# Applying a norm's gain to the weights instead of the activations in the first layer of a two-layer decoder step

**Profiler page.** One profiled execution on the slowest core, in us unless ns is written; L12 is line 12 of the kernel. 1 busy time (PEld: TensorE's weight loads), 2 busy tenths in 40 slices (PEclk: granted clock), 3 DMA queues, 4 the chain that ended last, 5 costly groups with the idle time before them and its releaser, 6 DMA issues.

```text
span 3190.2 us, 50357 instructions
## 1 busy us (share of the span) xinstructions
PE 2826.0 (89%) x17686; PEld 2725.6 (85%) x17686; DVE 1177.4 (37%) x2805; ACT 712.4 (22%) x1671; POOL 1342.1 (42%) x2013
## 2 busy tenths in 40 slices
PE   3999999999979999589999999999999802699994
PEld 3999999999979999488899889988988802699993
DVE  8344355433550000655541553455155401100006
ACT  4023212221140101223221322233133201110103
POOL 1244354443533333774556455554645400133323
PEclk7999999999989999899999999999999955799996
DMA  8221121211132222721111111111211111322227
GB/s 247 81 67 59 43 63 59 63 43 59 56 133 73 66 75 67 293 92 38 51 47 52 47 44 58 46 44 41 65 38 50 42 52 43 124 69 70 73 101 244
DMA packets 302784, 245.38 MB, mean 77 GB/s; under 512 B 11978, under 2 KB 279466, under 8 KB 301515
## 3 DMA queue, kind: packets, MB, share of 16 engines
q1 hardware_dynamic: 250684, 180.38, 17.9%
q10 hardware_dynamic: 51944, 63.03, 5.7%
HBM read 184.54 MB, written 63.15 MB: 78 GB/s over the span
## 4 chain that ended last, share of the span: by engine, by line
PE 81%; DVE 8%; SPq 6%; issue 2%; ACT 1%; DMA 1%; DVEq 0%; POOL 0%; ACTq 0%; POOLq 0%
PE ps L498 71%; SPq L355 6%; PE ps L535 3%; PE ps L590 2%; PE ps L616 2%; PE ps L603 2%; DVE xsp L1042 1%; DVE xsp L1244 1%; ACT pt L926 1%; DVE xsp L1107 1%; DVE xsp L1038 1%; DVE rstd L1215 1%; DMA vc<-out_sample_v 0%; PE ps L637 0%; PE ps L706 0%
## 5 line engine op out<-in xcount | busy, mean ns | idle before, releaser
L498 PE MATMUL ps<-xsp,wsp 128*128 128x344 f32 x14976 | 2422.9, 322 | 86.8 <-DVE mx L1264 24.3
L498 PEld LDWEIGHTS ps<-xsp,wsp 128*128 128x128 f32 x14976 | 2367.2, 189 | 130.4 <-issue 63.4
L397 POOL CAST wsp<-raw 128x512 fp32r<-128x512 f32 x272 | 219.1, 806 | 1178.9 <-PE ps L498 1048.1
L402 POOL TENSOR_SCALAR raw<-raw,prm 128x128 f32<-128x128 f32 x640 | 242.5, 396 | 475.7 <-PE ps L498 475.7
L399 POOL TENSOR_TENSOR wsp<-raw,wsp 128x512 fp32r<-128x512 f32 x272 | 400.0, 1470 | 50.4 <-POOL wsp L397 50.4
L1202 DVE TENSOR_TENSOR acc<-acc,stg 128x1032 f32<-128x1032 f32 x32 | 39.5, 1236 | 666.7 <-ACT stg L848 666.7
L409 POOL TENSOR_TENSOR wsp<-raw,wsp 128x512 fp32r<-128x512 f32 x160 | 220.5, 1378 | 29.4 <-POOL wsp L406 29.4
L406 POOL TENSOR_SCALAR wsp<-raw 128x128 fp32r<-128x128 f32 x640 | 184.1, 314 | 32.4 <-POOL raw L402 32.4
L847 ACT ACTIVATE stg<-ps 128x344 f32<-128x344 f32 x96 | 45.4, 473 | 641.3 <-PE ps L498 641.3
L913 ACT ACTIVATE mx<-mx 128x2 f32<-128x2 f32 x128 | 26.3, 206 | 442.6 <-DVE mx L1270 442.6
L916 ACT ACTIVATE pp<-pp,mx 128x256 f32<-128x256 f32 (+1 forms) x256 | 123.5, 484 | 0.0
(11 more groups left out here) (193 smaller groups left out, 2064.0 us busy)
## 6 DMA issues: line engine op xcount, KB each, us to landing
raw<-in_a_w_in SPq DMA_DIRECT2D x128, 256.0 KB, 2.8
raw<-in_b_w_qg SPq DMA_DIRECT2D x128, 256.0 KB, 2.8
o_t<-stg ACTq DMA_DIRECT2D x32, 516.0 KB, 3.6
xsp<-o_t SPq DMA_DIRECT2D x8, 2064.0 KB, 12.9
raw<-in_a_w_out SPq DMA_DIRECT2D x64, 256.0 KB, 2.7
raw<-in_b_w_out SPq DMA_DIRECT2D x64, 256.0 KB, 2.7
xsp<-x_t SPq DMA_DIRECT2D x7, 2064.0 KB, 17.1
x_t<-stg ACTq DMA_DIRECT2D x16, 516.0 KB, 2.8
```

What stands on the lines that cost most here:

```text
L397: pool.tensor_copy(hi, w).then_inc(S["w_hi"], 1)
L402: op = pool.tensor_scalar(w[:, k], w[:, k], prm[:, k0 + k, gain:gain + 1], 1.0, ALU.mult, ALU.mult)
L498: op = pe.matmul(ps[:, b0 + g, 0:TG], wsp[:, slots[j], wh, k, :], xsp[:, kk, xh, grp(g)], start=(j == 0 and k == 0 and n == 0), stop=(j == ...
```

**Old kernel.**

- device time, median of 3 runs: 3192.12 us (3189.97 to 3195.25)
- profiled execution, its own time: 3192.12 us
- span of the profile: 3190.2 us
- TensorE matmul busy: 2826.0 us (89%)
- VectorE busy: 1177.4 us (37%)
- ScalarE busy: 712.4 us (22%)
- GpSimd busy: 1342.1 us (42%)
- TensorE's share of the chain that ended last: 81%
- 486 projection matmuls in an iteration of layer A, in that chain: 76.32 us, 157 ns each
- DMA, mean over the span: 77 GB/s

**Task.**

```python
def rmsnorm(x, g):
    xf = x.astype(jnp.float32)
    y = xf * lax.rsqrt(jnp.mean(xf * xf, axis=-1, keepdims=True) + RMS_EPS) * g.astype(jnp.float32)
    return y.astype(x.dtype)

def rglru_layer(x, conv_prev, h0, g_pre, g_post, w_in, ...):
    xn = rmsnorm(x, g_pre)
    u, gate = jnp.split(xn @ w_in, 2, axis=-1)      # (1032 x 2048) @ (2048 x 4096)
    ...                                             # conv, block gates w_r and w_i, scan
    out = y @ w_out
    return x + rmsnorm(out, g_post), new_conv, h[:, -1]
```

**Change tried.** The gain of layer A's pre-norm is no longer multiplied into the input strips but into the weight quarters of `w_in`, where GpSimd splits them. The strips' high part becomes a plain copy, and the sixteen low-part instructions of a strip become one subtraction. The quarters of `w_in` (not those of `w_r`, `w_i` and `w_out`) take the branch of `split` with the gain: four `tensor_scalar` over the raw quarter, four more for the high part, then the subtraction. The counter `w_gained` starts 128 higher for layer B.

```diff
@@ GpSimd, layer A
             for c in range(3):
                 for j in range(NQ):
-                    split(j, i * (4 if j < 2 else 5) + c + 1, i * 16 + c * NQ + j - NQ, n + c * NQ + j + 1, None, 0,
-                          also=(i * 12) if c == 0 and j < 2 else None)
+                    split(j, i * (4 if j < 2 else 5) + c + 1, i * 16 + c * NQ + j - NQ, n + c * NQ + j + 1, R_GPRE, j * QK,
+                          also=(i * 12) if c == 0 and j < 2 else None, gained=i * 16 + c * NQ + j + 1)
             for slot in range(2):
                 split(slot, i * 4 + 4, i * 16 + 8 + slot, n + 12 + slot + 1, None, 0)
             for j in range(NQ):
-                split(G1_SLOTS[j], i * 5 + 4 + j // 2, i * 16 + 10 + j, n + 14 + j + 1, None, 0)
+                split(G1_SLOTS[j], i * 5 + 4 + j // 2, i * 16 + 10 + j, n + 14 + j + 1, R_GPRE, j * QK, gained=i * 16 + 12 + j + 1)
@@ GpSimd, layer B
                     split(j, i * NBC + c + 1 + loads[j], i * 40 + c * NQ + j - NQ + Q_B, i * 40 + c * NQ + j + 1 + W_B,
-                          R_GKV if c < 2 else R_BPRE, j * QK, gained=i * 40 + c * NQ + j + 1)
+                          R_GKV if c < 2 else R_BPRE, j * QK, gained=16 * A_ITERS + i * 40 + c * NQ + j + 1)
@@ VectorE, start
             dve.wait_ge(S["x_staged"], (n + 1) * NQ)
-            dve.tensor_tensor(xsp[:, :, 0, cols], st[:, n % 2, :, 0:w], prm[:, :, R_GPRE:R_GPRE + 1].to_broadcast([P, KT, w]), ALU.mult)\
-                .then_inc(S["x_hi"], 1)
+            dve.tensor_copy(xsp[:, :, 0, cols], st[:, n % 2, :, 0:w]).then_inc(S["x_hi"], 1)
             dve.wait_ge(S["x_hi"], n + 1)
-            for k in range(KT):
-                op = dve.scalar_tensor_tensor(out=xsp[:, k, 1, cols], in0=st[:, n % 2, k, 0:w], scalar=prm[:, k, R_GPRE:R_GPRE + 1],
-                                              in1=xsp[:, k, 0, cols].bitcast(F32), op0=ALU.mult, op1=ALU.subtract)
-            op.then_inc(S["x_lo"], 1)
+            dve.tensor_tensor(xsp[:, :, 1, cols], st[:, n % 2, :, 0:w], xsp[:, :, 0, cols].bitcast(F32), ALU.subtract)\
+                .then_inc(S["x_lo"], 1)
```

**Predicted.** The prediction took VectorE's strip preparation to bound the start, and the turns to be the tight place for GpSimd. It summed 3192 - 16 (start) + 4 (seven turns) = 3180 us, between 3171 and 3189.

**Outcome.** The edit cost 1.7% of the run time.

| | before | after |
|---|---|---|
| device time, median of 4 runs each | 3193.68 us (3189.97 to 3197.35) | 3246.92 us (3245.34 to 3247.03) |
| ratio, 95% interval | | 1.0166 (1.0151 to 1.018) |
| span of the profile | 3190.2 us | 3245.9 us |
| GpSimd busy | 1342.1 us (42%) | 1625.3 us (50%) |
| VectorE busy | 1177.4 us (37%) | 1139.6 us (35%) |

The change makes the kernel 53 us slower, 1.7%. I forecast 3180 us, a gain of 12 us.

A forecast was written before the change was run, and what follows sets the result against it.

The forecast's parts named there:

- The start: Up to the first projection matmul: shorter VectorE strip preparation lets it begin near 63 us, 15 to 16 us earlier.
- The split's own length: GpSimd's split of a weight quarter takes 4.2 us in place of 2.1, ahead of TensorE's 5.7 in steady state.
- The turn: Between layer A's iterations: first quarter's split, 5.0 us, just fits within 5.7; 0.6 us charged each, about 4 in all.
- The other side: Turns: splits stretched to 8 us, gates delayed, 2.5 to 3 us each; start gains only 8; 3203 us, chance 0.07 slower.

**Why the forecast of a gain was wrong.**

**What sets the loss.** In each of the seven turns between iterations of layer A, GpSimd can split the next iteration's first weight quarters only once the last gate is through, and about 7 us later VectorE begins its long instructions on the recurrence, which fill most of the following 15 us (296.66 to 311.59 us in the turn that was looked at). Beside those GpSimd stands still: an instruction of 0.29 us took 2.35 us beside a product of 2.30 us. With the gained split of 4.2 us only one quarter gets through ahead of them, where three did with the 2.1 us split before. The second took 8.3 us and the third 10.0 us, while TensorE uses a quarter in 5.65 us. TensorE waited for both (2.32 and 4.11 us in that turn), and a turn became 9.0 us longer, 63 us in all: 7.0 us by the late third quarter, 2.0 us by slower matmuls behind it. The start gained 12 us. Three runs show it. With the gain only in the four quarters split at the turn the kernel took 3246.1 us against 3197.6 us for the kernel before beside it, and its seven iterations 776.6 us, as with the gain in all sixteen (775.7 us; 712.6 us before). With all gained splits, but VectorE's long instructions in the recurrence cut to 8 columns, the kernel took 3172.34 us and had no wait in any turn. With the gain left out it took 3185.34 us against 3197.6 us, and its seven iterations 712.6 us.

**The start: right in kind and nearly in size.** I argued that VectorE's strip preparation sets the start, that the change takes at least 2 us from each strip, and that DMA leaves 15 to 16 us of it. A strip went from 6.6 to 3.5 us, and the first matmul came 13.2 us earlier, at 65.5 us instead of the 63 us I had set; behind the norm's setup 12.4 us were left. The copy took 1.23 us, well under the 2.29 us that I had taken as its bound. Of the 16 us in my sum 12 were had. I had not put the first gained split into the start: it ended 1.1 us behind VectorE's last part and released the first matmul.

**The split's own length: right.** I took 4.2 us from the gained splits of layer B, and undisturbed splits in layer A take the same. In steady state it costs nothing, as I said: the seven iterations took no longer with the twelve gained quarters away from the turn (775.7 us) than without them (776.6 us).

**The turn: the step that failed.** I named the turn as the tight place, since its first quarter is released only 5.7 us before TensorE wants it, and stretched the 4.2 us of a split by a fifth for VectorE, to 5.0 us. A fifth is the mean over the whole execution before the change (0.81 + 1.47 us for the two instructions of a split, against 0.61 + 1.30 us undisturbed); over layer A alone it was a third (0.95 + 1.61 us), and no mean holds at the turn. For the first quarter it was nearly right (5.2 us, in time for TensorE). I worked out nothing for the following quarters and charged 0.6 us a turn, 4 us in all, where 63 us were measured. The trace of before had what was needed: in the same turn a copy of 0.61 us took 2.69 us and a subtraction of 1.30 us took over 3 us beside the products and the scan. Laid out quarter by quarter against 5.65 us of TensorE, with each of VectorE's long instructions as a time in which GpSimd does nothing, the second and third quarter come late.

**The other side: its mechanism was in the main this one, its price too small.** As the strongest way to a loss I named splits stretched to 8 us by access shared with VectorE, at 2.5 to 3 us a turn, 3203 us in all. The stretch was 8.3 and 10.0 us. But that is two late quarters in a row: the third was 7.0 us late, where a single quarter of 8 us loses 2.4 us against TensorE's 5.65. Another 2.0 us a turn went to matmuls at the lower clock (granted clock 0.50 in the 2.5 us behind the second wait, against 1.00 in the 3.1 us before the first). I had charged nothing for the clock. The gates, which I had expected to be delayed too, were not: the first and the last of an iteration are 23.6 us apart in both traces.

**How sharp the edge is.** With the gained split in three long instructions, 3.3 us, the second quarter is ready 0.8 us after VectorE's first product has begun, no wait is left, and the kernel took 3182.26 us against 3197.6 us. With one more copy in it, about 4.1 us, it took 3228.28 us against 3197.69 us. My expectation of 3233 us for the three-instruction form fell by the same error as the prediction: I carried over the stretch from the changed kernel and didn't lay the splits out anew against VectorE's instructions. That GpSimd's short instructions as such make the loss isn't shown; cutting the three steps into twelve gave 3246.06 us, but at 4.5 us of work.

**What the two engines share.** The Trainium skill, "SBUF — State Buffer", section "Who interferes with whom", calls what VectorE and GpSimd share an exclusive lock: a VectorE instruction in a two-port mode or with two SBUF inputs and a GpSimd instruction hold it for the whole instruction, and the other is blocked. The rows agree both ways: 2.35 us for GpSimd's 0.29 us, and, with the split in three long instructions, 2.97 us for VectorE's product of 2.30 us, which had begun behind GpSimd's subtraction; beside an instruction with one operand in PSUM GpSimd kept its 1.41 us. Two operands in SBUF are not the only case in this kernel: beside VectorE's `tensor_scalar` of 1.23 us, with one operand in SBUF, GpSimd's four short instructions of the first quarter took 2.11 instead of 1.09 us.

**What to carry to other kernels.**

When work moves to GpSimd, look for the place where it is released late and needed soon, and lay out each piece there against VectorE's instructions that held GpSimd here (two SBUF operands above all), each as a time in which GpSimd stands still; a mean stretch over the stage says nothing about it. Follow the pieces until the engine that waits is ahead again, for each late one starts the next one late. Whether a helper engine gets through ahead of such a block is a matter of tenths of a microsecond, so the shortest form of its work counts there (3.3 us instead of 4.2 us turned +53 us into -15 us). Price a late operand of TensorE by how late it is, and add the slower matmuls behind it: here 7.0 and 2.0 us a turn. Slower matmuls between two waits added nothing.

**What the runs showed of the hardware.**

- On GpSimd the gain as one tensor_tensor with a broadcast operand over 128x512 took 1.05 us, as four tensor_scalar over 128x128 1.43 us; the copy to fp32r took 0.61 us in one instruction and 1.00 us in four copies (1.09 us as four tensor_scalar), the subtraction 1.30 us in one and 1.72 us in four.
- VectorE's copy from float32 to fp32r over 128x2048 in SBUF took 1.23 us, the subtraction with two SBUF operands 2.29 us.
